# A mixture of 16,384 experts: gathered rows, or dense products with a gate table

## The chip, the cores and the metric

The kernel runs on one core of one Trainium2 chip. The metric is the time of one execution on the device, in microseconds (us); the median of several runs counts.

## What is computed

One inference step of a hybrid backbone with two layers, for 128 context tokens and 512 latent tokens (640 in all, five token tiles of 128), model width 1024, all in float32. Each layer has a sequence mixer (convolution and scan, or attention), which the change does not touch, and then an expert mixer, which it replaces:

```python
def peer(h, w_q, subkeys, u_tab, v_tab):
    q = (ht @ w_q).reshape(T, PEER_HEADS, 2, PEER_HALF)          # 8 heads, 2 halves of 128
    s = jnp.einsum('thpd,hpnd->thpn', q, subkeys)                # 128 keys per half
    s1, i1 = lax.top_k(s[:, :, 0], PEER_TOPK)                    # 16 best of each half
    s2, i2 = lax.top_k(s[:, :, 1], PEER_TOPK)
    cand = (s1[..., :, None] + s2[..., None, :]).reshape(...)    # 256 sums
    sc, pos = lax.top_k(cand, PEER_TOPK)
    eidx = jnp.take_along_axis(i1 * N_KEYS + i2, pos)            # expert = i * 128 + j
    gate = jax.nn.softmax(sc, axis=-1)
    a = jax.nn.gelu(jnp.einsum('td,tkd->tk', xi, u_tab[ei]), approximate=False)
    return jnp.einsum('tk,tkd->td', gi * a, v_tab[ei])           # 128 experts a token
```

u_tab and v_tab have 16,384 rows of 1024 floats each (64 MiB) in every layer.

## The kernel before

The program is a list of stages, each with its own semaphores and a barrier behind it; five engines run their own instruction lists. `modulate` normalises the tokens and, with transposes on TensorE (L320), leaves them twice: `m.h` with tokens on the partitions and `m.hT` with the model width on the partitions. Its SP queue also starts the first loads of the stage after it (`first_queries`: the sub-keys and two chunks of `w_q`). Then `peer` runs.

In `peer` a unit is one token tile and one head, 40 units a layer. For the first token tile the queries are made ahead (L1338), for the rest a chunk at a time between units (`make_later`, L1313). For a unit TensorE makes the scores of 128 tokens against 2 x 128 keys (L1293), ScalarE copies them out (L1228), and VectorE chooses: `best16` (L1351 to L1355) takes the 16 best of each half and then of the 256 sums, and `select_experts` decodes the positions to expert numbers. GpSimd then issues 16 indirect DMAs for up-rows (L1190) and 16 for down-rows (L1194); each fetches one row of 4 KB per token, 512 KB in all, into one of eight slots. VectorE multiplies each up-row with the token and sums (`meet`, L1390). ScalarE applies the gelu (L1236), and after VectorE's gate (L1400) it makes a diagonal matrix per slot (L1240). TensorE multiplies diagonal and down-rows in two products of 512 columns and adds the 16 slots up in PSUM (`products`, L1303). VectorE gates the sum and adds it to the stream `m.x` (`add_y`, L1411, L1414). The unit after chooses while the present one is half way.

Other stages that the prediction refers to: the even layer's projection (L527 and L528, each weight block against 512 and then 128 tokens; written out without a loop) and the output projection (gate and add at L1030, L1033).

## Time and profile before

| | us |
|---|---|
| median of 3 runs (5226.15 to 5239.39) | 5232.81 |
| profiled execution, from the first to the last instruction | 5232.4 |
| TensorE busy in it | 3918.3 (75%) |
| GpSimd busy | 3138.9 (60%) |
| VectorE busy | 3046.2 (58%) |
| ScalarE busy | 1093.8 (21%) |
| bytes moved by DMA | 1482.66 MB, mean 283 GB/s |

The profiled execution is within 0.4 us of the median. PE is TensorE (PEld its weight loads), DVE is VectorE, ACT is ScalarE, POOL is GpSimd, SP issues DMAs only. A busy share is an average over stages with different limits, so the stages are read one by one.

### The profile page before, as it was taken

To read this page: it belongs to the slowest core of one execution; us is meant where nothing else is said; L and a number is where in the kernel's file an instruction comes from. 1 tells how busy PE (TensorE), PEld (TensorE's weight loads), DVE (VectorE), ACT (ScalarE), POOL (GpSimd) and SP (SyncE) were. 2 spreads that over 40 slices of the span, in tenths; PEclk is the share of its full clock that TensorE was granted. 3 is DMA by queue.
4 is the path that set the end of the run, shared out by engine and by line. 5 is a ranking of instruction groups with operands and counts; after the bars stand their busy time and mean duration, and the time that the engine had idled before them with its cause. 6 is when DMAs were issued, how large, how long until landed. Compare 5 with 4: busy or idle time off the path is not lost. (4 is left out here: it accounts for less than half of the span.)

```text
span 5232.4 us, 51066 instructions
## 1 busy us (share of the span) xinstructions
PE 3918.3 (75%) x11340; PEld 1901.7 (36%) x11340; DVE 3046.2 (58%) x6901; ACT 1093.8 (21%) x2566; POOL 3138.9 (60%) x2832
## 2 busy tenths in 40 slices
PE   8986787787787666676678898877787666766675
PEld 3544754333333222232233443533333223322232
DVE  2014744766666666666651552666666666667665
ACT  1002212212221222122211242222222221222222
POOL 0003603777777777777760331477777777777775
PEclk9998888898898888888888799888889888888888
DMA  4126017999999999999992401899999999999997
GB/s 159 58 64 175 4 36 267 387 364 361 362 362 359 354 356 358 359 357 353 356 346 77 121 1 32 315 381 365 363 363 354 359 358 364 356 353 359 357 359 302
DMA packets 525836, 1482.66 MB, mean 283 GB/s; under 512 B 52901, under 2 KB 162597, under 8 KB 525513
## 3 DMA queue, kind: packets, MB, share of 16 engines
q0 software_dynamic: 369216, 1342.42, 68.7%
q1 hardware_dynamic: 154352, 138.22, 8.2%
q8 instruction: 58, 0.95, 0.1%
q14 instruction: 130, 1.06, 0.1%
q10 hardware_dynamic: 2080, 0.01, 0.0%
HBM read 1476.98 MB, written 3.48 MB: 283 GB/s over the span
## 5 line engine op out<-in xcount | busy, mean ns | idle before, releaser
L1303 PE MATMUL ps<-arena,mod_scale 128*128 128x512 f32 x5120 | 2472.0, 645 | 1030.4 <-ACT mod_scale L1240 1027.8
L1303 PEld LDWEIGHTS ps<-arena,mod_scale 128*128 128x128 f32 x5120 | 1051.5, 208 | 2414.9 <-issue 2324.7
L1190 POOL DMA_INDIRECT arena<-in_peer_u,small x1280 | 1381.3, 1079 | 726.3 <-issue 377.8
L1194 POOL DMA_INDIRECT arena<-in_peer_v,small x1280 | 1503.0, 1174 | 470.1 <-issue 317.8
L1390 DVE CUSTOM_DVE_ANT_0 arena<-arena 128x1024 f32<-128x1024 f32 x1280 | 1518.2, 1223 | 412.7 <-DMA arena<-in_peer_u,small 290.7
L1240 ACT ACTIVATE mod_scale<-ident,tail 128x128 f32<-128x128 f32 x1280 | 391.4, 388 | 82.3 <-DVE tail L1400 82.3
L1400 DVE TENSOR_TENSOR tail<-tail,small 128x8 f32<-128x8 f32 x160 | 27.0, 169 | 500.6 <-ACT tail L1236 499.9
L268 POOL TENSOR_TENSOR arena<-arena 2x512 f32<-2x512 f32 x12 | 15.5, 1294 | 464.4 <-ACT arena L260 464.4
L1236 ACT ACT_TABLE_LOAD x80 | 102.6, 1283 | 864.1 <-DVE tail L1390 863.9
L1228 ACT ACTIVATE arena<-ps 128x256 f32<-128x256 f32 x80 | 30.6, 382 | 1073.7 <-PE ps L1293 1073.7
L1313 PE MATMUL ps<-hT 128*128 128x512 f32 x512 | 231.6, 606 | 11.6 <-DMA hT<-in_peer_w_q 11.6
L1232 ACT ACT_TABLE_LOAD x80 | 102.6, 1283 | 560.3 <-DVE tail L1368 560.1
L527 PE MATMUL ps<-hT,arena 128*128 128x512 f32 x384 | 198.5, 599 | 2.1 <-PEq L70 2.1
L249 PE MATMUL ps<-hT,silu_c 128*2 128x128 f32 x1152 | 138.1, 280 | 43.9 <-DMA hT<-in_w_mod 43.0
L1785 POOL TENSOR_TENSOR arena<-arena,small 128x640 f32<-128x640 f32 (+3 forms) x80 | 76.2, 954 | 157.1 <-DVE small L1829 157.1
L1017 PE MATMUL ps<-arena,hT 128*128 128x512 f32 x320 | 141.8, 606 | 3.9 <-PEq L70 3.9
L1313 PEld LDWEIGHTS ps<-hT 128*128 128x128 f32 x512 | 97.1, 195 | 126.0 <-issue 110.8
L548 DVE COPY arena<-ps 128x640 f32<-128x640 f32 x12 | 9.9, 824 | 205.0 <-PE ps L528 205.0
L249 PEld LDWEIGHTS ps<-hT,silu_c 128*2 128x2 f32 x1152 | 95.8, 87 | 87.2 <-DMA hT<-in_w_mod 57.3
L1411 DVE TENSOR_TENSOR ps<-ps,mod_gate 128x1024 f32<-128x1024 f32 x80 | 98.5, 1231 | 41.8 <-PE ps L1303 32.7
L1351 DVE MAX8 small<-arena 128x8 f32<-128x128 f32 (+1 forms) x240 | 80.8, 337 | 65.3 <-ACT arena L1228 44.6
L1414 DVE TENSOR_TENSOR x<-x,ps 128x1024 f32 (+1 forms) x80 | 97.7, 1221 | 29.0 <-DVE ps L1411 28.6
(221 smaller groups left out, 3611.4 us busy)
## 6 DMA issues: line engine op xcount, KB each, us to landing
hT<-in_w_mod SPq DMA_DIRECT2D x144, 256.0 KB, 3.8
arena<-in_peer_u,small POOLq DMA_INDIRECT x1280, 6.3
arena<-in_peer_v,small POOLq DMA_INDIRECT x1280, 6.4
arena<-in_even_w_in SPq DMA_DIRECT2D x8, 2048.0 KB, 8.9
arena<-in_peer_w_q SPq DMA_DIRECT2D x8, 2048.0 KB, 11.6
hT<-in_peer_w_q SPq DMA_DIRECT2D x32, 512.0 KB, 15.0
arena<-in_w_mod SPq DMA_DIRECT2D x6, 2048.0 KB, 8.5
arena<-in_odd_w_in SPq DMA_DIRECT2D x3, 2048.0 KB, 14.1
```

Source lines behind the costliest of these rows:

```text
L249: mm = pe.matmul(self.m.ps[0:2, at % self.BANKS, c % 4 * P:(c % 4 + 1) * P], self.m.cT[:, k0 + k, :], self.ring[:, slot, k, :], start=(k0 ...
L527: pe.matmul(m.ps[:, b, :], lhsT, m.hT[:, k, 0:512], start=first, stop=end)
L1017: mm = pe.matmul(m.ps[:, i % 8, :], m.hT[:, k, t * P:(t + 1) * P], slots[n][:, k, :], start=(k == 0), stop=(k == KD - 1))
L1190: pool.indirect_dma_start(u_rows[:, j], None, u_table, at).then_inc(m.u_landed[j], 16)
L1194: pool.indirect_dma_start(v_rows[:, j], None, v_table, at).then_inc(m.v_landed[j], 16)
L1232: nc.scalar.activation(exps, sel, ACT.Exp, bias=neg_max, accum_out=exp_sum).then_inc(S.exp_ready, 1)
L1236: nc.scalar.activation(active[:, q], dots[:, q], ACT.Gelu).then_inc(S.gelu_ready, 1)
L1240: nc.scalar.activation(diag[:, q, j], m.ident[:], ACT.Copy, scale=weight[:, q, j:j + 1])\
L1303: mm = pe.matmul(y_banks[b][:, c], diag[:, q, j], v_rows[:, j, c * 512:(c + 1) * 512], start=(q == 0 and j == 0), stop=(q == 1 and j == HA ...
L1313: mm = pe.matmul(later_bank[i], w_later[:, k], m.hT[:, k, P:s.N], start=(k == 0), stop=(k == s.KD - 1))
L1390: dve.tensor_tensor_reduce(u_rows[:, j], u_rows[:, j], h_cur[:, b], 1.0, 0.0, ALU.mult, ALU.add, dots[:, q, j:j + 1]).then_inc(S.dotted, 1)
L1411: dve.tensor_tensor(share, share, mod, ALU.mult).then_inc(S.y_gated, 1)
```

## The change

The expert mixer no longer gathers rows. It computes the up-products of all 16,384 experts with all 640 tokens, expert tile by expert tile, and the down-products in the same way; what the router chose becomes a table of gates, nonzero at 128 experts per token, that multiplies the activations between the two.

First half, 128 steps. SP loads a tile of 128 up-rows in four DMAs (runs of 1 KB) into one of four slots. VectorE turns it (`turn`, a transpose in blocks of 32 x 32), so that the width is on the partitions; for this `modulate` now leaves every eighth column of `m.h` together in `m.hT`. TensorE multiplies the tile with all tokens (`dots`: 8 blocks, 512 + 128 columns). ScalarE applies the gelu and stores the result to DRAM (`act_rows`). Beside this the choice of the next token tile runs: 8 heads, one in every third step (`choose`), decoding for all heads at once in the first step of a stage of 26 (`decode`), transposes of the chosen i, j and gate (`turn_choice`). For each of 16 groups of 8 tokens VectorE makes one-hot rows for i and j (`one_hot`), ScalarE multiplies the one for i by the gate (`apply_gate`), TensorE's product of the two over the 128 choices is the token's 128 x 128 gate matrix (`place_gates`), and ScalarE copies it out and stores 16 tokens at a time to DRAM (`gate_rows`).

Second half, 32 blocks of four expert tiles. SP loads four tiles of down-rows (2 MB), their activations (1.3 MB), and in every other block the gates of eight tiles (2.6 MB, runs of 512 bytes). VectorE multiplies activations and gates (`weigh`); TensorE makes ten outputs of 128 tokens by 512 columns, each from four products, and VectorE adds each to the total in `m.h` (`gather_y`); with the last block it also gates it and adds it to `m.x`.

All queries are made at the start for all tokens (`project`: 16 chunks, 8 blocks, 512 + 128 columns). Nothing of the mixer is in a hardware loop any more. The arithmetic stays float32. The diff, cut to what the text speaks of (removed: the body of `peer` before, which is shown above):

```diff
+        m.act_rows = nc.dram_tensor("act_rows", [s.E, P, N], F32).ap()
+        m.gate_rows = nc.dram_tensor("gate_rows", [N // STRIPE, P, s.E, STRIPE], F32).ap()
...
-                    mm = pe.transpose(m.ps[:, i % 8, j * P:(j + 1) * P], m.h[:, t, k * P:(k + 1) * P], m.ident[:])
+                    part = m.h[:, t, k * P:(k + 1) * P] if half == 0 else m.h[:, t, k::KD]
+                    mm = pe.transpose(m.ps[:, i % 8, j * P:(j + 1) * P], part, m.ident[:])
...
+    u_table = a.peer_u[l].rearrange("(i m a) (q d) -> i q a m d", m=4, a=32, q=QUADS)
+    v_table = a.peer_v[l].rearrange("(n k j) d -> n j k d", k=BLOCK, j=P)
...
+                for q in range(QUADS):
+                    sp.dma_start(u_raw[32 * q:32 * q + 32, i % U_SLOTS], u_table[i, q])\
+                        .then_inc(S.u_landed[i % U_SLOTS], 16)
...
+            for n in range(BLOCKS):
+                if n == 0:
+                    sp.wait_ge(S.gates_full, 2 * N // HOT)
+                    sp.wait_ge(S.gates_out, 2 * N // HOT)
+                    for b in range(2):
+                        sp.wait_ge(S.gates_stored[b], 16 * TG // 2)
+                    sp.wait_ge(S.decoded, T)
+                    sp.wait_ge(S.misc_out, MISC)
...
+                if n >= 2:
+                    sp.wait_ge(S.y_full, OUTS * (n - 1))
+                sp.dma_start(v_in[:, n % 2], v_table[n]).then_inc(S.v_landed[n % 2], 16)
...
+                sp.dma_start(w_in[n % 2], m.act_rows[n * BLOCK:(n + 1) * BLOCK].rearrange("k j t -> j k t"))\
+                    .then_inc(S.w_in_landed[n % 2], 16)
+                if n % 2 == 0:
+                    g = n // 2
+                    if g >= 2:
+                        sp.wait_ge(S.weighed, GBLOCK * (g - 1))
+                    sp.dma_start(g_in[:, g % 2].rearrange("p g i t -> p g (i t)"),
+                                 m.gate_rows[:, :, g * GBLOCK:(g + 1) * GBLOCK, :].rearrange("g j i t -> j g (i t)"))\
+                        .then_inc(S.g_landed[g % 2], 16)
...
+                    for k in range(KD):
+                        lhsT = slots[n % 2][:, k, c * P:(c + 1) * P]
+                        pe.matmul(m.ps[:, b, :], lhsT, m.hT[:, k, 0:512], start=(k == 0), stop=(k == KD - 1))
+                        mm = pe.matmul(m.ps[:, b + 1, 0:N - 512], lhsT, m.hT[:, k, 512:N], start=(k == 0),
...
+            def turn_choice(t):
+                pe.wait_ge(S.decoded, t + 1)
+                dst = next_bank()
+                for c, part in enumerate((pair[:, 0], pair[:, 1], gate.rearrange("p h k -> p (h k)"))):
+                    mm = pe.transpose(dst[:, c * P:(c + 1) * P], part, m.ident[:])
...
+            def place_gates(n):
+                pe.wait_ge(S.gated, n + 1)
+                for half in range(2):
...
+                    for c in range(4):
+                        tok = 4 * half + c
+                        mm = pe.matmul(m.ps[:, 6 + half, c * P:(c + 1) * P], hot_j[:, n % 2, tok], hot_i[:, n % 2, tok],
+                                       start=True, stop=True)
...
+            def dots(i):
+                pe.wait_ge(S.u_ready, i + 1)
+                if i >= 2:
+                    pe.wait_ge(S.gelu_done, i - 1)
+                b = 2 * (i % 2)
+                for k in range(KD):
+                    lhsT = u_turned[:, i % 2, k]
+                    pe.matmul(m.ps[:, b, :], lhsT, m.hT[:, k, 0:512], start=(k == 0), stop=(k == KD - 1))
+                    mm = pe.matmul(m.ps[:, b + 1, 0:N - 512], lhsT, m.hT[:, k, 512:N], start=(k == 0),
+                                   stop=(k == KD - 1))
...
+            for i in range(TILES):
+                dots(i)
+                if i == 0:
+                    for c in range(4):
+                        score(1, c)
+                    continue
+                t, r, placed, _ = step(i - 1)
+                if r == 0 and t < T:
+                    turn_choice(t)
+                for k in placed:
+                    place_gates(t * GROUPS + k)
+                if r == SCORES_STEP and t + 2 < T:
+                    for c in range(4):
+                        score(t + 2, c)
...
+            for n in range(BLOCKS):
+                pe.wait_ge(S.weighed, BLOCK * (n + 1))
...
+                    if at >= 8:
+                        pe.wait_ge(S.y_out, at - 7)
+                    for k in range(BLOCK):
+                        mm = pe.matmul(m.ps[:, at % 8, :], w_in[n % 2][:, k, t * P:(t + 1) * P],
+                                       v_in[:, n % 2, k, half * 512:(half + 1) * 512], start=(k == 0),
+                                       stop=(k == BLOCK - 1))
+                    mm.then_inc(S.y_full, 1)
...
+            def gelu(i):
+                act.wait_ge(S.dots_full, i + 1)
...
+                nc.scalar.activation(act_out[:, i % ACT_SLOTS], m.ps[:, b:b + 2, :].rearrange("p b n -> p (b n)")[:, 0:N],
+                                     ACT.Gelu).then_inc(S.gelu_done, 1)
...
+            def store_acts(i):
+                act.wait_ge(S.gelu_done, i + 1)
+                act.dma_start(m.act_rows[i], act_out[:, i % ACT_SLOTS]).then_inc(S.act_stored[i % ACT_SLOTS], 16)
...
+            def apply_gate(t, k):
+                n = t * GROUPS + k
+                act.wait_ge(S.hot_ready, n + 1)
+                for tok in range(HOT):
+                    one = hot_i[:, n % 2, tok]
+                    e = nc.scalar.activation(one, one, ACT.Copy, scale=chosen[:, t % 2, 2, k * HOT + tok:k * HOT + tok + 1])
+                e.then_inc(S.gated, 1)
...
+            def gates_out(n):
+                g = n // 2
+                for half in range(2):
+                    act.wait_ge(S.gates_full, 2 * n + half + 1)
...
+                    nc.scalar.activation(gates[:, g % 2, :, at:at + 4].rearrange("p i t -> p t i"),
+                                         m.ps[:, 6 + half, :].rearrange("p (t i) -> p t i", t=4), ACT.Copy)\
...
+                    act.dma_start(m.gate_rows[g], gates[:, g % 2]).then_inc(S.gates_stored[g % 2], 16)
...
+                for k in placed:
+                    apply_gate(t, k)
...
+            def choose(t, h):
+                dve.wait_ge(S.misc_out, scores_made(t) + h // 2 + 1)
...
+                    best16(scores[:, t % 2, h, p], rest[:, p], top[:, h, p], top_at[:, h, p])
...
+                best16(sums, sums_rest, sel[:, h], sel_at[:, h * TOPK:(h + 1) * TOPK])
+                dve.sem_inc(S.topped, 1)
...
+            def decode(t):
+                dve.tensor_tensor(gate, sel, sel[:, :, 0:1].to_broadcast(wide), ALU.subtract).then_inc(S.soft_ready, 1)
...
+                c(dve.tensor_scalar(place[:, 0:half], sel_at, 4, None, ALU.logical_shift_right))
+                c(dve.tensor_scalar(place[:, half:2 * half], sel_at, 15, None, ALU.bitwise_and))
+                c(dve.tensor_copy(placef, place))
...
+                    c(dve.tensor_tensor(same, placef[:, p * half:(p + 1) * half].unsqueeze(2).to_broadcast(grid),
+                                        m.iota.unsqueeze(1).to_broadcast(grid), ALU.is_equal))
+                    by_head = same.rearrange("p (h k) j -> p h k j", h=H)
+                    c(dve.tensor_tensor(by_head, by_head, top_atf[:, :, p].unsqueeze(2).to_broadcast([P, H, TOPK, TOPK]),
+                                        ALU.mult))
+                    c(dve.tensor_reduce(pair[:, p], same, AX.X, ALU.add))
+                dve.wait_ge(S.exp_ready, t + 1)
...
+                c(dve.tensor_tensor(gate, gate, exp_sum.unsqueeze(2).to_broadcast(wide), ALU.mult))
+                dve.sem_inc(S.decoded, 1)
...
+            def one_hot(t, k):
+                c(dve.tensor_tensor(hot_j[:, n % 2], chosen[:, t % 2, 1, toks].unsqueeze(2).to_broadcast(grid), axis,
+                                    ALU.is_equal))
+                dve.tensor_tensor(hot_i[:, n % 2], chosen[:, t % 2, 0, toks].unsqueeze(2).to_broadcast(grid), axis,
+                                  ALU.is_equal).then_inc(S.hot_ready, 1)
...
+            def turn(i):
+                    dve.wait_ge(S.dots_full, i - 1)
+                dve.transpose(u_turned[:, i % 2].rearrange("p c (m a) -> p m c a", m=4),
+                              u_raw[:, i % U_SLOTS].rearrange("p m (b c) -> p m c b", b=32)).then_inc(S.u_ready, 1)
...
+            def weigh(i):
+                dve.tensor_tensor(w, w, g_in[:, g % 2, :, i % GBLOCK], ALU.mult).then_inc(S.weighed, 1)
...
+            def gather_y(n, o):
+                dve.tensor_tensor(y, y, m.ps[:, at % 8, :], ALU.add).then_inc(S.y_out, 1)
+                if n == BLOCKS - 1:
+                    dve.wait_ge(S.y_out, at + 1)
+                    c(dve.tensor_tensor(y, y, m.gate[:, min(t, 1), cols], ALU.mult))
+                    c(dve.tensor_tensor(m.x[:, t, cols], m.x[:, t, cols], y, ALU.add))
...
+            for h in range(6):
+                choose(0, h)
+            turn(0)
+            turn(1)
+            for h in range(6, H):
+                choose(0, h)
+            dve.wait_ge(S.iota_made, 2)
+            for i in range(TILES):
+                if i + 2 < TILES:
+                    turn(i + 2)
+                t, r, placed, head = step(i)
+                if r == 0 and t < T:
+                    decode(t)
+                for k in placed:
+                    one_hot(t, k)
+                if head is not None:
+                    choose(t + 1, head)
+            for k in range(BLOCK):
+                weigh(k)
+            for n in range(BLOCKS):
+                if n + 1 < BLOCKS:
+                    for k in range(BLOCK):
+                        weigh((n + 1) * BLOCK + k)
+                for o in range(OUTS):
+                    gather_y(n, o)
```

## Rows read from the trace of the kernel before

**Rows 1.** The span cut at the two mixers; busy us by engine (instructions).
```profile
core 0: us, PE busy (x) PEld busy (x) DVE busy (x) ACT busy (x) POOL busy (x), PEclk, DMA share, GB/s
824.20:2750.60 1926.40, 1398.91 (x3248) 629.54 (x3248) 1268.88 (x3000) 406.80 (x1024) 1451.18 (x1280) 0.86 0.96 355
...
3289.50:5211.20 1921.70, 1397.59 (x3248) 629.00 (x3248) 1273.16 (x3000) 406.82 (x1024) 1433.09 (x1280) 0.86 0.96 356
```

**Rows 2.** Page, costliest groups: products and gathers; busy, mean ns, idle before.
```profile
L1303 PE MATMUL ps<-arena,mod_scale 128*128 128x512 f32 x5120 | 2472.0, 645 | 1030.4 <-ACT mod_scale L1240 1027.8
...
L1190 POOL DMA_INDIRECT arena<-in_peer_u,small x1280 | 1381.3, 1079 | 726.3 <-issue 377.8
L1194 POOL DMA_INDIRECT arena<-in_peer_v,small x1280 | 1503.0, 1174 | 470.1 <-issue 317.8
```

**Rows 3.** TensorE in order of time, projection: start us, us, engine, line, x records.
```profile
90.03 2.05 PE L527 MATMUL ps<-hT,arena 128*128 128x512 f32 x2 [2.08 <-PEq L70]
...
94.29 1.02 PE L527 MATMUL ps<-hT,arena 128*128 128x512 f32 x2
...
95.37 1.02 PE L527 MATMUL ps<-hT,arena 128*128 128x512 f32 x2
...
299.80 10.47 PE L530 MATMUL ps<-arena,hT 128*128 128x512 f32 x24
```

**Rows 4.** The same view in the mixer: two product groups, two weight loads.
```profile
2508.26 16.91 PE L1303 MATMUL ps<-arena,mod_scale 128*128 128x512 f32 x32 [14.16 <-ACT mod_scale L1240]
...
2709.93 13.97 PE L1303 MATMUL ps<-arena,mod_scale 128*128 128x512 f32 x32 [2.73 <-ACT mod_scale L1240]
...
5199.10 0.19 PEld L1303 LDWEIGHTS ps<-arena,mod_scale 128*128 128x128 f32 x1 [0.24 <-issue]
...
5207.68 0.19 PEld L1303 LDWEIGHTS ps<-arena,mod_scale 128*128 128x128 f32 x1 [0.24 <-issue]
```

**Rows 5.** The same view: products of 128 columns, a chunk of early queries.
```profile
843.30 7.41 PE L1338 MATMUL ps<-hT,arena 128*128 128x128 f32 x64 [0.60 <-DMA arena<-in_peer_w_q]
```

**Rows 6.** VectorE in order of time: the choice of one head.
```profile
2529.44 0.29 DVE L1351 MAX8 small<-arena 128x8 f32<-128x128 f32 x1
...
2534.23 0.18 DVE L1363 CAST small<-small 128x32 f32<-128x32 uint32 x1
2534.56 0.43 DVE L1365 TENSOR_TENSOR arena<-small 128x256 f32<-128x256 f32 x1
...
2538.20 0.15 DVE L1368 TENSOR_SCALAR tail<-small 128x1 f32<-128x1 f32 x1
```

**Rows 7.** Groups by line and shape on VectorE and ScalarE: busy, mean ns.
```profile
L1240 ACT ACTIVATE mod_scale<-ident,tail 128x128 f32<-128x128 f32 x1280 | 391.4, 388 | 82.3 <-DVE tail L1400 82.3
...
L1414 DVE TENSOR_TENSOR x<-x,ps 128x1024 f32 x68 | 83.0, 1221 | 28.6 <-DVE ps L1411 28.6
...
L1374 DVE TENSOR_TENSOR arena<-small,iota 128x256 f32<-128x256 f32 x160 | 68.0, 425 | 20.8
...
L680 DVE TENSOR_TENSOR_SCAN arena<-ones,arena 128x128 f32<-128x128 f32 x40 | 22.4, 560 | 1.4
...
L1030 DVE TENSOR_TENSOR arena<-ps,mod_gate 128x512 f32<-128x512 f32 x20 | 13.8, 692 | 120.6 <-PE ps L1017 120.6
...
L786 DVE TENSOR_TENSOR arena<-arena 128x640 f32<-128x640 f32 x16 | 13.5, 885 | 0.0
...
L540 ACT ACTIVATE arena<-ps 128x640 f32<-128x640 f32 x12 | 8.4, 703 | 195.0 <-PE ps L528 195.0
```

**Rows 8.** DMA issues: KB each, median us from issue to landing.
```profile
out_y_sample<-h SPq DMA_DIRECT2D x4, 512.0 KB, 3.5
```

**Rows 9.** Stretches as in group 1: projection, 512-byte runs, 2 KB runs.
```profile
94.29:289.80 195.51, 195.51 (x724) 109.04 (x723) 9.07 (x11) 7.73 (x11) 0.00 (x0) 1.00 0.15 54
379.00:386.00 7.00, 2.19 (x11) 1.33 (x12) 5.18 (x12) 2.79 (x3) 0.00 (x0) 0.50 1.05 265
3276.00:3286.00 10.00, 7.72 (x32) 6.28 (x32) 9.86 (x9) 4.27 (x8) 0.00 (x0) 0.52 1.04 356
```

More of the change, by code:

```diff
@@ L34, in __call__ @@
         self.n += 1
-        hold(self.engine, self.sem, self.offset + self.n, self.step)
+        self.engine.wait_ge(self.sem, self.n)
 class Shapes:
@@ L1074, in early @@
         for i in range(2):
[L1075 removed]
+            m.early.load(sp, i, slots[i], interleaved(a.peer_w_q[l], i))
     return early
[L1079 to L1107 removed]
+STAGE, SCORES_STEP = 26, 12
@@ L1108, in take @@
         free[0] += words
-        assert free[0] <= ARENA
-        return m.arena[:, free[0] - words:free[0]]
-    q_cur = take(2 * P).rearrange("p (s n) -> p s n", s=2)
-    scores = take(2 * s.E).rearrange("p (s n) -> p s n", s=2)
+        ap = work[:, free[0] - words:free[0]]
+        return ap.bitcast(dt) if dt is not F32 else ap
+    same = take(H * TOPK * TOPK).rearrange("p (k j) -> p k j", j=TOPK)
+    sums, sums_rest = take(TOPK * TOPK), take(TOPK * TOPK)
     rest = take(2 * s.E).rearrange("p (s n) -> p s n", s=2)
-    sums = take(TOPK * TOPK)
@@ L1116, in peer @@
-    sums_rest = take(TOPK * TOPK)
-    same = take(2 * TOPK * TOPK).rearrange("p (s k j) -> p s k j", s=2, k=TOPK)
-    fm = [0]
-    def tiny(words, dt=F32):
-        fm[0] += words
-        assert fm[0] <= 256
-        ap = m.small[:, fm[0] - words:fm[0]]
-        return ap.bitcast(dt) if dt is not F32 else ap
-    index = tiny(2 * TOPK, U32).rearrange("p (b k) -> p b k", b=2)
-    gate = tiny(2 * TOPK).rearrange("p (b k) -> p b k", b=2)
-    top = tiny(2 * TOPK).rearrange("p (s k) -> p s k", s=2)
@@ L1196, in _ @@
[L1196 to L1210 removed]
+            pool.iota(count, pattern=[[1, P]], base=0, channel_multiplier=0).then_inc(S.iota_made, 1)
@@ L1243, in later_out @@
-            def later_out(c, i):
-                hold(act, S.later_full, c + 1, S.act_step)
-                nc.scalar.activation(queries[:, bass.ds(c % CHUNKS, 1), P:s.N].rearrange("p one n -> p (one n)"),
-                                     later_bank[i], ACT.Copy).then_inc(S.later_used, 1)
-            def unit(act, n, b, making):
-                if not last(n):
-                    made = [CHUNKS, n, 2 * n - TWICE][making]
-                    stage(n + 1, 1 - b, made)
-                    scores_out(n + 1)
-                weigh(n, 0)
-                for chunk, i in chunks(n, b, making)[:1]:
-                    later_out(chunk, i)
-                if not last(n):
-                    softmax(n + 1)
-                for chunk, i in chunks(n, b, making)[1:]:
-                    later_out(chunk, i)
-                weigh(n, 1)
@@ new lines, in _ @@
+            for g in range(4):
+                misc_to(keysT[:, 4 * g:4 * g + 4], 512, "p (c n) -> p c n")
+            for n in range(4):
+                for c in range(4):
+                    query_out(4 * n + c)
+                    if c == 0 and n >= 2:
+                        scores_out(0, n - 2)
+            scores_out(0, 2)
+            scores_out(0, 3)
+            for i in range(TILES):
+                gelu(i)
+                if i == 0:
+                    for c in range(4):
+                        scores_out(1, c)
+                else:
+                    t, r, placed, _ = step(i - 1)
+                    if r == 0 and t < T:
+                        choice_out(t)
+                    for k in placed:
+                        gates_out(t * GROUPS + k)
+                    if r == SCORES_STEP and t + 2 < T:
+                        for c in range(4):
+                            scores_out(t + 2, c)
+                store_acts(i)
+                t, r, placed, _ = step(i)
+                if r == 0 and t < T:
+                    softmax(t)
+                for k in placed:
+                    apply_gate(t, k)
```

504 lines of the change are left out of this document (232 added, 272 removed).

## The prediction

> **What bounds the kernel now.** I read the stages first: the span cut where the mixer begins and ends in each layer. The mixer is 1926.4 us in the first layer and 1921.7 us in the second, 3848.1 of 5232.4 us, and in both the 16 DMA engines are 0.96 busy at 355 GB/s while TensorE is busy 1399 us [rows 1]. Everything else, 5232.4 - 3848.1 = 1384.3 us, the change leaves alone. Next the costliest groups: 1280 gathers of up-rows and 1280 of down-rows, 512 KB each, whose issue alone takes GpSimd 1079 and 1174 ns, and beside them the products that add the down-rows up, 5120 records that wait 1030 us in front, nearly all of it for ScalarE's diagonals, which wait for the dots [rows 2]. So the mixer is bound by bytes: 640 gathers of each table in a layer, 671 MB, at 355 GB/s are 1890 of the 1926 us. What dense products save is those bytes: each table is read once (64 MiB). What they cost stands on TensorE, so its price per product is the row that decides.
>
> **The price of a float32 product.** In the projection TensorE runs products of 512 and of 128 columns by one weight block, as the new dots do (8 weight blocks a tile, 512 + 128 columns of tokens). One product is two records of MATMUL: the listing has x2 where the code has one call per block. Of the 24 x 8 = 192 pairs the first two run at a lower clock; the 190 from 94.29 to 299.80 us take 205.51 / 190 = 1.082 us each [rows 3], and the granted clock of that stretch is 1.00, the level of 2.4 GHz [rows 9]. For 512 columns with a weight load of its own, as in the new down-products, the mixer's last weight loads are 20 apart in 5207.68 - 5199.10 = 8.58 us, two to a product: 0.858 us [rows 4]. For 128 columns, 64 records are 7.41 us: 0.232 us a product [rows 5].
>
> **TensorE's work in one layer of the new mixer.** Turning the keys: 16 transposes, 16 x 0.23 = 4. Queries: 16 chunks x 8 blocks x 1.082 = 138 (this replaces the query work of the old mixer, which goes with its 1926 us). Scores: 5 token tiles x 16 x 0.232 = 19. Dots over all experts: 128 tiles x 8 x 1.082 = 1108. Gate table: 640 tokens x one 128-column product = 148. Choice transposes: 15 x 0.23 = 3. Down-products: 32 blocks x 10 outputs x 4 x 0.858 = 1098. Sum 2518 us, 592 more than the whole old stage, with nothing waited for. The same operations as before touch 128 experts per token; the dense ones touch 16,384.
>
> **What lies beside it in the first half (dots, 128 steps).** A step of TensorE is 8 x 1.082 = 8.65 us, 10.5 with a gate group (8 x 0.232 more). VectorE in a step: one turn of the up-tile (1024 elements), in 5 of 8 steps two one-hot compares of 1024 at 1.22, in a quarter of them the choice of one head. The choice runs 2529.44 to 2538.20, 8.8 us, with some 0.15 us between chained operations (2534.23 + 0.18 to 2534.56) [rows 6]. The 32x32 turn has no row. Its bounds: 1.2 us, an elementwise pass over 1024, and 4.5 us, eight of the 128-element scans at 560 ns [rows 7]; I take 1.2, since it is a pass over the same elements and the scan, which feeds each result back, is the odd one. The Trainium skill (Vector Engine (DVE) Microarchitecture Reference, 3.8) says that the turn sustains one element per cycle per lane; by it the term would be about that lower bound, and no row here shows it. With the decoding below (5 x 18 / 128) VectorE's mean is then 1.2 + 1.6 + 2.2 + 0.7 = 5.7 us a step, under TensorE's 10. ScalarE: the gelu 0.70, eight gate scalings at 391.4 / 1280 = 0.31 us each, two evacuations at most 0.70 [rows 7], 4.6 us, and its two DMA issues. The up-tile is 512 KB per 10 us and the activation store 320 KB, a quarter of what the gathers move now. All of these are covered by TensorE. For a gate group the order is: VectorE's turn and compares, 1.2 + 2.6; ScalarE's scalings, 2.5; ready 6.4 us after the previous dots and wanted at 8.65 or 10.5, so the cover is 2 to 4 us.
>
> **Where TensorE has to wait.** Four places have no cover. (1) Start: the last scores come when the queries end, and VectorE chooses two more heads (2 x 8.8) and turns a tile before the first dots: about 18.5 us. (2) Decoding a token tile on VectorE: six passes over 2048 elements at 0.425 + 1792 x (1.221 - 0.425) / 768 = 2.28 us [rows 7], eight small ones of 0.3 and 13 gaps of 0.15, 18 us in all. TensorE's transposes of the choice are queued right behind the dots of one step, so it loses 1.2 + 18 - 8.65 = 10.6 us, four times, and 17.0 us at the first tile, where the last two choices come ahead of it (18.8 + 1.2 + 18 against two dots and four score groups, 21). The dots queued behind the transposes wait with them. (3) The passage to the second half: the last gate columns are stored after the last dots, and SP starts the first loads only when that store has landed: 1 MB, about 5 us by 3.5 for 512 KB [rows 8]; then down-tile and activations (3.4 MB in long runs, 356 GB/s) and gates (2.6 MB in 512-byte runs; the nearest transfer moved 265 GB/s) [rows 9], 9.6 + 9.9 + 2, and four weighings at 0.885 [rows 7]: about 31 us. (4) The clock: after 14.16 us of idling a group of 32 records took 16.91 us where 2.73 us of idling left 13.97, and the first two pairs after 2.08 us took 4.26 us, not 2.16 [rows 3, 4]. So 3 us for each of seven stops: 21 us. Between the stops I take the clock as in the projection. Together 18.5 + 42.4 + 17.0 + 31 + 21 = 130 us, and 2 us for the last gather, gate and add.
>
> **Second half.** A block takes TensorE 34.3 us; VectorE 4 x 0.885 + 10 x 0.692 = 10.5 [rows 7]; the loads 21.5 us where gates come along. VectorE waits for the next activations ahead of gathering the current block, and with eight banks TensorE goes on for 8 x 3.43 = 27.5 us, so loads up to 27.5 - 3.5 - 0.7 = 23.3 us cost nothing. That is the thinnest cover. Edits with one answer: hT with every eighth column per transpose (paced by VectorE, nothing), the early loads in another order, and the loops written out (the projection is written out too and runs at 1.082).
>
> **Sum.** 2518 + 130 + 2 = 2650 us a layer; 1384.3 + 2 x 2650 = 6684.3 us against the span 5232.4; the median of the runs is 0.4 above that span, so **6685 us**, slower by 28%.
>
> **The rivals.** A: the first half is bound by the chain turn, one-hot, scaling. If the turn costs 4.5, a step with a choice takes VectorE 15.5 us, its lag of 5 exceeds the cover of a gate group and costs about 4.3 us in some 28 steps (120), and its 3.3 us more stand in six stops (20): 140 a layer, 6965 us. For it: no row has a turn; against: its nearest row is the elementwise one, and even so VectorE's mean step is 9 of 10 us. B: the second half is bound by its loads. Each us above 23.3 in the 16 blocks with gates costs 16 us a layer; at 33 us (runs of 512 bytes at half the rate seen) 155 a layer, 6995 us. For it: the cover is 1.8 us of 21.5; against: 265 GB/s was seen for such runs, and the stage moves 4.6 MB in 34 us, 134 GB/s. C, on the other side: products for which one record would do. It decides below an average of 0.61 us for 512 columns, where 2518 falls to 1795 and a layer to the old 1924. At half price TensorE needs 1259, VectorE's 5.7 us a step then bounds the first half (723), the loads the second (some 740: 25.7 + 3.4 in every other block, 17.2 in the rest), and with queries, keys and scores 80 and stops 60 a layer is about 1600, the whole 4584 us: faster. Against it: every float32 product in the trace is two records [rows 3 to 5]. The Trainium skill (Perfetto Trace Analysis, Engine Utilization) halves the array's rate for FP32_LOW_HIGH; read as the whole price, 512 columns would cost an estimated 0.43 us, which is C, but 0.858 is what two records take, so the trace disagrees with that reading.
>
> **How the numbers follow.** Forecast 0.72, A 0.12, B 0.13, C 0.02, 0.01 for a mixture that ends within 0.3%. Faster by over 0.3% 0.02, within 0.3% (about what a measurement of this kernel can tell from no change) 0.01, slower 0.97. Range: below, the stops at half their price, 6685 - 130 = 6555; above, A whole and B up to loads of 32 us, 6970; C and the far end of B lie outside.
>
> **What would show it.** TensorE over 90% busy in the mixer with pairs 1.08 us apart and a granted clock near full; DMA share falling from 0.96 to about 0.3 to 0.4; ten stops on VectorE's decoding and two on the first load of gates. Wrong would be: waits of TensorE for weighings in every other block (B), for scalings in most steps (A), or one record per product (C).

## The result, and the profile after

| | before | after |
|---|---|---|
| median of 4 runs, us | 5236.10 | 6639.82 (6633.63 to 6642.95) |
| ratio, 95% interval | | 1.268 [1.266, 1.270] |
| span of the profiled execution, us | 5232.4 | 6631.8 |
| TensorE busy in it | 3918.3 (75%) | 6173.2 (93%) |
| GpSimd busy | 3138.9 (60%) | 255.7 (4%) |

The changed kernel is slower by 27%; the forecast was 6685 us with a range of 6555 to 6970. The profiled execution is the fastest of the four, 6 us under the median.

First the span cut at the two mixers, then the first mixer cut at its own seams: keys and queries up to the first dots, the first half, the passage, the second half (busy us by engine, granted clock, DMA share, GB/s).

```profile
core 0: us, PE busy (x) PEld busy (x) DVE busy (x) ACT busy (x) POOL busy (x), PEclk, DMA share, GB/s
823.80:3448.30 2624.50, 2526.36 (x8639) 1354.71 (x8639) 1083.66 (x1826) 484.56 (x989) 0.49 (x2) 0.98 0.36 117
3988.65:6610.20 2621.55, 2526.05 (x8639) 1354.58 (x8639) 1083.58 (x1826) 484.40 (x989) 0.50 (x2) 0.98 0.36 117
...
823.80:985.10 161.30, 146.03 (x561) 84.19 (x561) 38.70 (x152) 17.11 (x25) 0.49 (x2) 0.95 0.15 40
985.10:2314.80 1329.70, 1278.66 (x5519) 783.12 (x5519) 729.62 (x1207) 466.44 (x964) 0.00 (x0) 0.98 0.34 112
2314.80:2344.40 29.60, 0.02 (x1) 0.02 (x1) 3.03 (x4) 1.02 (x2) 0.00 (x0) 0.57 0.97 322
2344.40:3448.30 1103.90, 1101.66 (x2560) 487.38 (x2560) 312.31 (x464) 0.00 (x0) 0.00 (x0) 1.00 0.40 130
```

These lines answer to [rows 1]. The mixers grew by 698 and 700 us; what lies outside them is 6631.8 - 5246.0 = 1385.8 us, against 1384.3 before. The DMA share fell from 0.96 to 0.36, and TensorE is busy 0.96 of the mixer at a granted clock of 0.98. So the bound moved from the transfers to TensorE, and a half's length is now TensorE's own work plus a few stops.

TensorE's longest waits in the whole span (line, what it waited for, us in all, times, longest) and the groups of the page that carry the time (answering to [rows 2]):

```profile
PE ps L1260 <- DVEq L1478: 97.7, 10, 10.9
PE ps L1332 <- DVE arena L1507: 58.1, 2, 29.6
...
PE ps L1281 <- DVE arena L1499: 30.6, 2, 15.3
```

```profile
L1332 PE MATMUL ps<-arena 128*128 128x512 f32 x5120 | 2202.2, 593 | 58.1 <-DVE arena L1507 58.1
L1281 PE MATMUL ps<-hT,arena 128*128 128x512 f32 x4096 | 2112.6, 598 | 30.6 <-DVE arena L1499 30.6
...
L1499 DVE STREAM_TRANSPOSE arena<-arena 128x1024 f32<-128x1024 f32 x256 | 525.1, 2052 | 1123.6 <-PE ps L1282 1111.1
...
L1395 ACT ACTIVATE arena<-ps 128x512 f32<-128x512 f32 x320 | 312.2, 1062 | 30.2 <-PE ps L1270 30.2
...
L1270 PE MATMUL ps<-arena 128*128 128x128 f32 x2560 | 312.0, 275 | 0.0
```

Ten stops on the decoding (L1478, ahead of the transposes of the choice, L1260), two on the first weighing (the passage), two on the first turned tile: the places that the prediction named; every other wait in the mixers adds up to 7 us. A new product is two records, as in [rows 3 to 5]: a layer has 32 x 40 = 1280 down-products and the listing has 5120 records for two layers. The timeline of TensorE at the start and at the first decoding, then at the passage of each layer and at the start in the second layer (start us, us, line, x records, idle before):

```profile
985.10 2.07 PE L1281 MATMUL ps<-hT,arena 128*128 128x512 f32 x2 [15.28 <-DVE arena L1499]
...
988.79 1.02 PE L1281 MATMUL ps<-hT,arena 128*128 128x512 f32 x2
...
989.88 1.02 PE L1281 MATMUL ps<-hT,arena 128*128 128x512 f32 x2
...
1018.68 0.90 PE L1260 MATMUL ps<-ident,h 128*128 128x128 f32 x3 [10.95 <-DVEq L1478]
1019.37 1.91 PE L1281 MATMUL ps<-hT,arena 128*128 128x512 f32 x2
...
1022.92 0.59 PE L1281 MATMUL ps<-hT,arena 128*128 128x512 f32 x1
...
2344.38 30.91 PE L1332 MATMUL ps<-arena 128*128 128x512 f32 x65 [29.63 <-DVE arena L1507]
...
4149.62 2.08 PE L1281 MATMUL ps<-hT,arena 128*128 128x512 f32 x2 [15.28 <-DVE arena L1499]
...
4155.91 1.02 PE L1281 MATMUL ps<-hT,arena 128*128 128x512 f32 x2
...
5507.36 37.95 PE L1332 MATMUL ps<-arena 128*128 128x512 f32 x84 [28.44 <-DVE arena L1507]
```

From 988.79 to 989.88 a pair of 512 and 128 columns is 1.09 us, the 1.082 of the projection. The first two pairs after these two stops take 988.79 - 985.10 = 3.69 and 1022.92 - 1019.37 = 3.55 us instead of 2.16; the granted clock is 0.60 and 0.61 in these two stretches and 1.00 behind them. So the clock costs 1.5 and 1.4 us there. It is not the same everywhere: 1.2 to 1.7 us at the ten decodings, 3.0 at the start in the second layer (three pairs in 4155.91 - 4149.62 = 6.29 us for 3.25), and 2.9 and 1.8 at the passages (65 and 84 records at 0.429 us each). That is some 11 us a layer for seven stops.

VectorE in order of time: the first operation of one choice and of the next, then a turn and the decoding behind it.

```profile
969.43 0.29 DVE L1438 MAX8 h<-arena 128x8 f32<-128x128 f32 x1 [12.87 <-ACT arena L1344]
...
976.20 0.29 DVE L1438 MAX8 h<-arena 128x8 f32<-128x128 f32 x1
...
1000.48 2.03 DVE L1499 STREAM_TRANSPOSE arena<-arena 128x1024 f32<-128x1024 f32 x1 [0.25 <-DVE h L1442]
1002.44 0.24 DVE L1460 TENSOR_TENSOR h<-h 128x128 f32<-128x128 f32 x1
1002.61 0.28 DVE L1461 CAST h<-h 128x256 f32<-128x256 uint32 x1
1002.92 0.23 DVE L1463 TENSOR_SCALAR h<-h 128x128 uint32<-128x128 uint32 x1
...
1018.27 0.29 DVE L1477 TENSOR_TENSOR h<-h 128x128 f32<-128x128 f32 x1
```

A choice is 6.8 us, the decoding 1018.56 - 1002.44 = 16.1, a turn 2.0.

### The profile page after: what moved, and what is told of

Its sections match the earlier page's. It is cut to its first block and busy times, and to the rows that moved or that the text cites. A ratio compares the mean times of both kernels' runs of the same rounds, so it can differ in the third digit from the quotient of the medians.

```text
span 6631.8 us, 56228 instructions
## 1 busy us (share of the span) xinstructions
PE 6173.2 (93%) x22122; PEld 3352.8 (51%) x22122; DVE 2671.3 (40%) x4553; ACT 1249.3 (19%) x2496; POOL 255.7 (4%) x276
## 5 line engine op out<-in xcount | busy, mean ns | idle before, releaser
L1332 PE MATMUL ps<-arena 128*128 128x512 f32 x5120 | 2202.2, 593 | 58.1 <-DVE arena L1507 58.1
L1281 PE MATMUL ps<-hT,arena 128*128 128x512 f32 x4096 | 2112.6, 598 | 30.6 <-DVE arena L1499 30.6
L1332 PEld LDWEIGHTS ps<-arena 128*128 128x128 f32 x5120 | 974.4, 190 | 1284.7 <-issue 1214.0
L1282 PEld LDWEIGHTS ps<-hT,arena 128*128 128x128 f32 x4096 | 782.5, 191 | 988.1 <-issue 988.1
L1499 DVE STREAM_TRANSPOSE arena<-arena 128x1024 f32<-128x1024 f32 x256 | 525.1, 2052 | 1123.6 <-PE ps L1282 1111.1
L1282 PE MATMUL ps<-hT,arena 128*128 128x128 f32 x4096 | 790.0, 275 | 0.0
L1519 DVE TENSOR_TENSOR h<-h,ps 128x512 f32<-128x512 f32 x620 | 400.5, 686 | 616.9 <-PE ps L1332 616.1
L1281 PEld LDWEIGHTS ps<-hT,arena 128*128 128x128 f32 x4096 | 627.9, 194 | 30.9 <-DVE arena L1499 30.9
L1385 ACT ACTIVATE arena<-arena,mod_scale 128x128 f32<-128x128 f32 x1280 | 391.0, 388 | 415.5 <-DVE arena L1490 412.5
L1395 ACT ACTIVATE arena<-ps 128x512 f32<-128x512 f32 x320 | 312.2, 1062 | 30.2 <-PE ps L1270 30.2
L1270 PE MATMUL ps<-arena 128*128 128x128 f32 x2560 | 312.0, 275 | 0.0
L1270 PEld LDWEIGHTS ps<-arena 128*128 128x128 f32 x2560 | 298.7, 192 | 0.0
L1229 PE MATMUL ps<-hT,arena 128*128 128x512 f32 x512 | 262.2, 594 | 0.0
L528 PE MATMUL ps<-hT,arena 128*128 128x512 f32 x384 | 198.0, 597 | 2.2 <-PEq L70 2.2
L1490 DVE TENSOR_TENSOR arena<-mod_scale 128x1024 f32<-128x1024 f32 x160 | 196.0, 1225 | 5.5
L1488 DVE TENSOR_TENSOR arena<-mod_scale 128x1024 f32<-128x1024 f32 x160 | 189.9, 1187 | 0.0
L1230 PEld LDWEIGHTS ps<-hT,arena 128*128 128x128 f32 x512 | 97.3, 190 | 122.4 <-issue 122.4
## 6 DMA issues: line engine op xcount, KB each, us to landing
arena<-gate_rows SPq DMA_DIRECT2D x32, 2560.0 KB, 19.1
```

The lines of the kernel that those rows point to most:

```text
L528: pe.matmul(m.ps[:, b, :], lhsT, m.hT[:, k, 0:512], start=first, stop=end)
L1229: pe.matmul(m.ps[:, b, :], lhsT, m.hT[:, k, 0:512], start=(k == 0), stop=(k == KD - 1))
L1270: mm = pe.matmul(m.ps[:, 6 + half, c * P:(c + 1) * P], hot_j[:, n % 2, tok], hot_i[:, n % 2, tok], start=True, stop=True)
L1281: pe.matmul(m.ps[:, b, :], lhsT, m.hT[:, k, 0:512], start=(k == 0), stop=(k == KD - 1))
L1282: mm = pe.matmul(m.ps[:, b + 1, 0:N - 512], lhsT, m.hT[:, k, 512:N], start=(k == 0), stop=(k == KD - 1))
L1332: mm = pe.matmul(m.ps[:, at % 8, :], w_in[n % 2][:, k, t * P:(t + 1) * P], v_in[:, n % 2, k, half * 512:(half + 1) * 512], start=(k == 0), ...
```

## The experiments

A theory and three rivals were tested. Theory: TensorE's float32 work bounds both halves, and the stops on VectorE come on top. Rival A: VectorE's and ScalarE's chain bounds the first half. Rival B: loads bound the second half. Rival C: not the dense form but the price of a float32 product makes it slow. The last two kernels ask what bounded the kernel before. Where no interval is given, the kernel was run once beside the others.

**The stop on the decoding, moved.** The transposes of the choice go one step later on TensorE and ScalarE.

```diff
-                if r == 0 and t < T:
+                if r == 1 and t < T:
                     turn_choice(t)
...
-                    if r == 0 and t < T:
+                    if r == 1 and t < T:
                         choice_out(t)
```

> The dense kernel with one part moved: TensorE's transposes of a token tile's choice, and ScalarE's copy of them, come one step later, so that VectorE's decoding has the dots of two steps beside it and not of one. If the stops at the decoding (ten, 97.7 us in the trace of the dense kernel) and the clock lost behind them (1.7 us each) stand on the path, 75 to 100 us go: about 6560 us. The remainder is the turn of the tile after next, which waits behind the decoding (2 + 15.9 + 2 us against two steps of 8.65). Rival: the wait only changes its name, TensorE waits as long for that turn: 6640 us, no change.

Measured: 6572.09 us (6570.94 to 6577.69), ratio to the kernel before 1.256 [1.253, 1.258]; 68 us under the changed kernel, a little less than the 75 to 100 expected. TensorE's waits in the first half of layer 0, where the changed kernel has 49.6 us on L1260 and 15.3 on L1281:

```profile
PE ps L1281 <- DVE arena L1499: 23.0, 6, 15.3
PE ps L1260 <- DVEq L1478: 6.3, 5, 2.3
```

The first moved place in TensorE's timeline:

```profile
1018.94 0.88 PE L1260 MATMUL ps<-ident,h 128*128 128x128 f32 x3 [2.29 <-DVEq L1478]
1021.12 2.08 PE L1281 MATMUL ps<-hT,arena 128*128 128x512 f32 x2 [1.29 <-DVE arena L1499]
...
1023.41 1.91 PE L1281 MATMUL ps<-hT,arena 128*128 128x512 f32 x2
...
1025.55 1.17 PE L1281 MATMUL ps<-hT,arena 128*128 128x512 f32 x2
```

Each stop of some 10 us became one or two of 1 to 2.3 us: 64.9 us of waits in that half became 29.3, and the two spans differ by 6631.8 - 6569.9 = 61.9 us in two layers. The next turn on VectorE is what is late now, because it is queued behind the decoding. The clock gave nothing back: after stops of 2.29 and 1.29 us the first two pairs take 1025.55 - 1021.12 = 4.43 us, more than the 3.55 after a stop of 11, and at all ten places the first three pairs lose 18 us together, against 14 in the changed kernel.

**The turn, twice.** Every up-tile is turned twice into the same place.

```diff
-                dve.transpose(u_turned...).then_inc(S.u_ready, 1)
+                for again in (True, False):
+                    one = dve.transpose(u_turned...)
...
+                one.then_inc(S.u_ready, 1)
```

> The dense kernel with VectorE's turn of every up-tile done twice, 2.05 us more in each of 256 steps, 525 us more of VectorE. If TensorE bounds the first half, only the stops get longer (12 us a layer) and some gate groups after a choice come about 1 us late: 6665 to 6740 us. Rival A (the chain turn, one-hot, scaling bounds the first half): the 525 us appear in full, 7165 us.

Measured: 6780.75 us, 141 more for 256 x 2.05 = 525 us of added VectorE work, and 41 over the upper end expected for a first half bound by TensorE. Its waits:

```profile
PE ps L1260 <- DVEq L1478: 122.8, 10, 14.5
PE ps L1270 <- ACT arena L1385: 78.3, 82, 2.5
...
PE ps L1281 <- DVE arena L1500: 34.6, 2, 17.3
```

25 us more at the stops, 4 at the start, and a wait that the changed kernel does not have: the gate products (L1270) wait 82 times for the scalings, 78 us. The spans differ by 6779.0 - 6631.8 = 147 us; of the remaining 40, 37 are TensorE's own records, as many as before and longer (busy 6210.5 against 6173.2), at a mean granted clock of 0.960 against 0.964. So the cover of a gate group is thin, as the prediction had it, and A's chain is real; but at a turn of 2.05 us no gate product waits for it, and at 4.1 it costs some 71 us a layer. A is not the changed kernel's bound.

**The gate table, twice.** Each 128-column product is issued twice.

```diff
-                    for c in range(4):
+                    for c in (0, 1, 2, 3, 0, 1, 2, 3):
                         tok = 4 * half + c
```

> The changed kernel with each 128-column product of the gate table issued twice into the same place. If the table costs its TensorE time (640 x 0.232 = 148 us a layer as forecast), the time grows by 2 x 148 to 6936 us; the trace has 312 us for it in both layers, so up to 6950. If TensorE really waits for the one-hots and their scaling there, part of the second issue falls into that wait and the growth is under 200 us.

Measured: 6926.91 us, 287 more, 144 a layer against the 148 of the sum: 0.224 us a product. TensorE's waits are those of the changed kernel (97.6 us on L1260, 30.5 on L1281), so the table costs TensorE's time and nothing else.

**Half the down-products.**

```diff
-                    for k in range(BLOCK):
+                    for k in range(BLOCK // 2):
```

> The dense kernel with half of the down-products left out (two of four expert tiles in a block are not multiplied); loads, weighing and gathering are as they were. TensorE's part of a block falls from 34.3 to 17.2 us. If the price of products were all that there is, 1098 us go: 5540 us. By the order of loads, rival B then appears: the loads of a block start when the block before last is done, gates land some 20 us later, and with weighing (3.3), one gather (0.7) and two outputs (3.4) a block with gates takes 28 us, one without 19, on average 23.5: only 690 us go, 5950 us, and TensorE waits for gathering in every block.

Measured: 5969.91 us. The second half of layer 0, by engine:

```profile
2343.70:3110.20 766.50, 589.83 (x1280) 253.19 (x1280) 301.82 (x464) 0.00 (x0) 0.00 (x0) 0.89 0.57 187
```

TensorE's wait in both layers, and two stops in its timeline:

```profile
PE ps L1332 <- DVE h L1519: 342.9, 60, 11.1
```

```profile
2699.54 17.43 PE L1332 MATMUL ps<-arena 128*128 128x512 f32 x40 [1.08 <-DVE h L1519]
2727.20 19.64 PE L1332 MATMUL ps<-arena 128*128 128x512 f32 x40 [10.22 <-DVE h L1519]
```

A block takes 766.5 / 32 = 24.0 us, 17.2 of it products. TensorE stops 10.2 us in blocks with gates and 1.1 in the others. The prediction's rule for the cover gives just that: with banks for 8 outputs of 1.72 us it is 8 x 1.72 - 3.5 - 0.7 = 9.5 us at half price, the loads of a block with gates take some 20 (the gates land 19.1 us after their issue), and the difference is 10. At full price the cover is 23.3, and TensorE did not stop.

**Down-products in bfloat16.** ScalarE writes bfloat16 copies of the down-tiles, the weighing writes bfloat16. Because the copies free the buffers, a down-tile's load waits for the cast and the load of activations for the weighing, where both waited for the products before.

```diff
-                    sp.wait_ge(S.y_full, OUTS * (n - 1))
+                    sp.wait_ge(S.v_cast, BLOCK * (n - 1))
                 sp.dma_start(v_in[:, n % 2], v_table[n])
...
+                if n >= 2:
+                    sp.wait_ge(S.weighed, BLOCK * (n - 1))
                 sp.dma_start(w_in[n % 2], m.act_rows...)
...
-                        mm = pe.matmul(m.ps[:, at % 8, :], w_in[n % 2]..., v_in[:, n % 2, k...]
+                        mm = pe.matmul(m.ps[:, at % 8, :], w_b[n % 2]..., v_b[:, n % 2, k...]
```

> The changed kernel with the operands of the down-products in bfloat16 (ScalarE writes bfloat16 copies of the down-tiles, the weighing writes bfloat16 activations; values are rounded, sums stay float32). My theory: the second half is 64 blocks of 40 products at two records of 0.43 us each, TensorE's price alone; with one record of about 0.215 us a product a block is 8.6 us of TensorE, and the next limits are the loads (9.6 us a block and 9.9 more in every other, mean 14.5) and VectorE (10.2). So the second half falls from about 1100 to between 465 and 640 us a layer, the whole to 5370 to 5720 us, with waits of TensorE for the weighing or the loads in most blocks. Rival (float32 has nothing to do with it, a product costs what its 512 columns cost, or the casts on ScalarE bound the block): within 2% of 6640 us.

Measured: 5285.13 us, 85 under the lower end. The down-products on the page:

```profile
L1338 PE MATMUL ps<-hT,arena 128*128 128x512 bf16 x2560 | 622.8, 409 | 259.5 <-DVE h L1536 199.4
```

The second half of layer 0 by engine, and a run of products in TensorE's timeline:

```profile
2343.60:2769.60 426.00, 311.20 (x1280) 131.88 (x1280) 298.70 (x464) 120.79 (x124) 0.00 (x0) 0.86 1.00 336
```

```profile
2659.65 15.49 PE L1338 MATMUL ps<-hT,arena 128*128 128x512 bf16 x71
```

One record per product now (x2560 where float32 has x5120), and 15.49 / 71 = 0.218 us each, at a granted clock of 1.00: a quarter of 0.858. The Trainium skill (TensorE: Matmul & The Clock Gate, Wait — 56ns, not 53.3ns?) has 215.7 ns for 512 columns at the higher clock; the trace agrees with it for bfloat16 and is four times that for float32. The second half fell from 1103.9 to 426.0 us, 13.3 a block, and the DMA share is 1.00 at 336 GB/s: bytes bound it, as they bounded the kernel before.

**The same, with the late load.** This edit is undone alone: the down-tile's load waits for the products of two blocks before.

```diff
-                    sp.wait_ge(S.v_cast, BLOCK * (n - 1))
+                    sp.wait_ge(S.y_full, OUTS * (n - 1))
```

> The kernel with bfloat16 down-products, with one difference: the load of a down-tile waits until the products of two blocks before are done (as in the changed kernel), not until that tile has been cast. It separates the price of a record from the earlier loads. With half the products left out and the loads as in the changed kernel a block took 24.0 us, 17.2 of it TensorE. If the release of the buffers sets that, a block here takes 24.0 less the 8.6 us that a block of TensorE's work is shorter, about 15.4, up to 19 where weighing and gates wait in turn: the second half 490 to 610 us in place of 426, the whole 5410 to 5650. If the bytes alone set the block (13.3 us in the kernel with earlier loads), nothing changes: 5270 to 5300 us.

Measured: 5895.02 us, over both expectations: 22.8 us a block. The second half of layer 0:

```profile
2343.60:3074.40 730.80, 347.91 (x1280) 139.19 (x1280) 303.03 (x468) 120.70 (x124) 0.00 (x0) 0.72 0.61 198
```

What the SP queue waits for in it (L1196 is the load of the down-tiles), and TensorE:

```profile
SPq L1196 <- PE ps L1338: 654.1, 30, 27.5
```

```profile
PE ps L1338 <- DVE h L1536: 365.2, 30, 17.4
```

The rule that I gave, 24.0 less TensorE's 8.6, was wrong: a block here is nearly as long as with products of twice the length (24.0). SP waits 654 of the 731 us for products, and TensorE waits in each block for VectorE's first gather, which VectorE does after the weighing of the next block. So what repeats is the loop of release, loads, weighing, first gathers, the last two of ten outputs, and release again; the other eight outputs run beside it. So the cheap products, with the late load, take the second half from 1103.9 to 730.8 us, and the earlier load from there to 426.0.

**Both halves in bfloat16.** On top of the kernel with bfloat16 down-products: tokens, turned tiles (cast by ScalarE) and one-hots in bfloat16, three slots for up-tiles, transposes of the choice one step later. Values are rounded; sums stay float32, and so do queries and scores.

```diff
-                    lhsT = u_turned[:, i % 2, k]
-                    pe.matmul(m.ps[:, b, :], lhsT, m.hT[:, k, 0:512], ...)
+                    lhsT = ub[:, i % 2, k]
+                    pe.matmul(m.ps[:, b, :], lhsT, hTb[:, k, 0:512], ...)
...
+                if i + 2 < TILES:
+                    cast(i + 2)
```

> As the kernel with bfloat16 down-products, and the dots and the gate table in bfloat16 too, with the transposes of the choice one step later. TensorE's step of the first half falls from 8.65 us to about 2.2 (and 0.5 for a gate group), so VectorE bounds it: a turn 2.0, choices 8 x 6.7 / 26 = 2.1, one-hots 16 x 2.4 / 26 = 1.5, decoding 15.9 / 26 = 0.6 make 6.2 us a step, with waits up to 7: 790 to 900 us a layer in place of about 1256. With queries and scores 161, start 15, passage 30 and a second half of 465 to 640 a layer is 1460 to 1750, the whole 4300 to 4880 us, faster than the kernel before (5236). Rival: the first half is not bound by TensorE's price but by its chain turn, one-hots, scaling, evacuation (10 us a step already, hidden behind equal figures): then the first half stays, and the whole is what the other kernel gives, 5300 to 5650 us, slower than before.

Measured: 4261.06 us (4255.31 to 4267.89), ratio to the kernel before 0.814 [0.813, 0.815]: 39 us under the lower end expected. It beats both kernels. Its two halves in layer 0, by engine:

```profile
985.10:1797.90 812.80, 465.49 (x2823) 248.37 (x2823) 720.39 (x1207) 559.14 (x1089) 0.00 (x0) 0.79 0.58 183
1829.20:2255.20 426.00, 311.63 (x1280) 131.88 (x1280) 298.71 (x464) 120.78 (x124) 0.00 (x0) 0.86 1.00 336
```

TensorE's waits in the first of them:

```profile
PE ps L1279 <- ACT arena L1396: 204.8, 79, 7.3
PE ps L1292 <- ACT mod_scale L1426: 93.5, 76, 16.4
PE ps L1269 <- DVEq L1508: 58.3, 5, 12.3
```

Now the first half is what A described: VectorE is busy 720 of 813 us, TensorE 465, and TensorE waits for the scalings at 79 of the 80 gate groups, and beside that for casts and the decoding. The granted clock is 0.79 there; what that costs was not tested. So the dense form wins with products of one record in both halves; with the down-products alone it did not (5285 against 5236). This kernel also has the earlier loads and the later transposes, so not all of its gain is the price of products.

**Up-rows of 2 KB, and of 1 KB, in the kernel before.** As many gathers, with half and then a quarter of each up-row.

```diff
-    u_table = a.peer_u.rearrange("l e d -> (l e) d")
+    u_table = a.peer_u.rearrange("l e (h d) -> (l e h) d", h=2)
...
-                        pool.indirect_dma_start(u_rows[:, j], None, u_table, at)
+                        pool.indirect_dma_start(u_rows[:, j, 0:D // 2], None, u_table, at)
```

> The gathering kernel with up-rows of 2 KB in place of 4 KB, from other places of the table, and dots over half the width; everything else as it was. This asks what bound the kernel before. If bytes do, a layer's gathers are 503 MB, 1417 us at 355 GB/s, and next is GpSimd's issue with 640 x (1.08 + 1.17) = 1442 us: 4350 to 4450 us. Rival: the chain from dots over gelu and diagonals to TensorE bounds it (1030 us of TensorE's waits): no change by more than VectorE's 1.2 us per dot, above 5000 us.

> The kernel before, with up-rows of 1 KB (a quarter of each, from other places of the table) and dots over that quarter; as many gathers, down-rows whole. With 2 KB up-rows a mixer took 1766 us at a DMA share of 0.86. If GpSimd's issue is the second bound (0.98 us busy and some 0.3 us before the next, 1280 times, about 1.27 us each, 1630 us, and the start and end of the stage where it waits, near 1700), the time stays between 4760 and 4895 us. If the bytes still bound it (5/8 of 671 MB at 355 GB/s, 1182 us, under TensorE's 1399), a mixer falls to about 1440 us and the whole to 4200 to 4350 us.

Measured: with 2 KB 4895.31 us, between what the two readings had expected; with 1 KB 4757.82, at the lower end of the range for GpSimd's issue. A quarter fewer bytes took off 341 us, and an eighth fewer after that 137. The first mixer with 1 KB rows, and GpSimd's timeline in it:

```profile
824.20:2508.80 1684.60, 1401.31 (x3248) 631.12 (x3248) 755.76 (x3000) 407.58 (x1024) 1240.33 (x1280) 0.91 0.75 257
```

```profile
1801.37 0.95 POOL L1190 DMA_INDIRECT arena<-in_peer_u,small  x1 [0.30 <-issue]
1802.62 0.95 POOL L1190 DMA_INDIRECT arena<-in_peer_u,small  x1 [0.30 <-issue]
```

The DMA share is down to 0.75, so bytes no longer bound the stage; GpSimd issues back to back, 0.95 us and 0.30 before the next, 1280 x 1.25 = 1600 of 1685 us. The expectation for 2 KB rows was a miss mainly for want of that 0.30: I had priced GpSimd by its busy time. VectorE's dots shrank with the rows (busy 1268.9 to 755.8 us), and these two runs do not separate them from the bytes; that the bytes bound the kernel before rests on its DMA share of 0.96 [rows 1]. With it "bound by bytes" was right, but the next bound stood only 1926 - 1685 = 242 us a mixer below it.

## Why the prediction was right

**The sum by its steps.** All in us a layer; the forecast's terms put together as the stages above are cut.

| stage | forecast | measured, layer 0 |
|---|---|---|
| keys, queries, first scores, start (4 + 138 + 4 + 18.5) | 164 | 161.3 |
| first half (1108 + 148 + 15 + 3, stops 17.0 + 42.4, clock 6 x 3) | 1351 | 1329.7 |
| passage | 31 | 29.6 |
| second half, clock and tail (1098 + 3 + 2) | 1103 | 1103.9 |
| sum | 2650 | 2624.5 |

The step that decided, the price of a float32 product of two records read from other stages, held to a fraction of a per cent. TensorE's 2518 us carry 95% of the layer, so the errors had little room. The span is 52.5 us under the forecast's 6684.3: 25.5 and 28.4 in the two mixers, less 1.5 outside them. The median, 6 us above the profiled run, is 45 under.

**Terms of the wrong size.**
- The choice was taken at 8.8 us and the decoding at 18. They are 6.8 and 16.1, mostly because the gap between chained operations is some 0.03 us here (1002.61 + 0.28 is followed at 1002.92), where [rows 6] has 0.15; and the cast in [rows 6] (0.33 us with its gap) is no longer made per head. The gap does not belong to the operations; what in the loop before made it was not tested. The later stops follow by the prediction's own rule with the new numbers: 2.0 + 16.1 - 8.65 = 9.5 against (49.6 - 10.95) / 4 = 9.7.
- The first decoding stop was put at 17.0 us; it is 10.95, by the two choices ahead of it (4 us less) and the shorter decoding (2); two longer turns (1.7 more) and the slow first pairs of TensorE beside them (1.5) cancel.
- The turn was taken at 1.2 us between bounds of 1.2 and 4.5; it is 2.05, in between. The pass over 1024 elements that I leaned on is 1.2 here too (1225 ns at L1490), so the turn takes 1.7 times as long; why was not tested. It did no harm, by luck: the cheaper choice made up for it, and VectorE's mean step is 729.6 / 128 = 5.7 us, as forecast. The rule of the Trainium skill that I weighed (Vector Engine (DVE) Microarchitecture Reference, 3.8) puts the turn too low in this layout.
- The evacuation of gates was bounded at 0.70 us and takes 1.06. It writes every sixteenth element; ScalarE's copy of as many elements in order is 0.60 (L1344). The cover held anyway. That this is due to the stride was not tested.
- The passage was put at 31 us, but its terms add up to 30.0 (5 + 9.6 + 9.9 + 2 + 3.5); it is 29.6.
- The clock costs 1.2 to 3.0 us a stop and some 11 us a layer, where the forecast had 3 for each and 21. The group of [rows 4] was the upper end of what came, the two pairs of [rows 3] (4.26 against 2.16) the middle. What makes one stop dearer than another of the same length (1.5 and 3.0 us after 15.28 in the two layers) was not found.

**The rivals.** A is not the bound, and the doubled turn shows how far off it was: at 4.1 us, near A's 4.5, the whole is 6781 us, not 6965; mechanism and place as described (the gate group first), the price of the chain half; that the shorter choices make this difference was not tested. B is refuted for this kernel (no wait on loads after the first block), and its rule for the cover fits the half products. C did not come, since nothing in the change takes one record, but its mechanism is shown, in bfloat16 and at a quarter of the price, where it had reckoned with half: its first half of 723 us became 813, and its second of 740 is 766.5 with half the products and 731 in bfloat16, both with the loads as in the change. With the latter and the measured queries and passage its whole would be 1386 + 2 x (161 + 813 + 31 + 731) = 4858, an estimate, not its 4584, in which it had halved the queries too and set VectorE's busy time as the step.

**What bounded the kernel before** was read rightly, with one thing left out: GpSimd's issue just under the bytes. It had no bearing on the forecast, which removes both.

## What to carry to other kernels

Trading gathered bytes for dense arithmetic is decided by the price per product in the type in hand: read the time of one product in any stage of the old trace before counting operations. The records alone do not give it: two in float32 against one in bfloat16, but four times the time. When a bound is lifted, look at once for the loop of releases and loads behind it; here one wait, of a load for the cast and not for the products, was worth 305 us a layer once products were cheap, where float32 products had left no wait on loads behind the first block. GpSimd's issue of gathers costs its busy time plus the gap between two of them, and both belong in a bound.

## What the runs showed of the hardware

- A product of 512 columns is two records and 0.858 us in float32, one record and 0.218 us in bfloat16, both at a granted clock of 1.00.
- A transpose of a 128 x 1024 float32 tile in 32 x 32 blocks takes VectorE 2.05 us in this layout, where an elementwise pass takes 1.2.
- A stop of TensorE costs up to 3.0 us afterwards through its clock: 1.2 to 3.0 after stops of 9.4 to 29.6 us in the changed kernel, 0.1 to 3.0 after two of 1.0 to 2.3 and 1.3 to 1.6 us with the later transposes.
- An indirect gather of 128 rows costs GpSimd 0.95 us and 0.30 before the next where it goes fastest, for rows of 1, 2 or 4 KB alike; at 4 KB and a DMA share of 0.96 single ones take up to 2.0 us.
